# An encoder block on eight cores: x loaded as whole rows, q0 gathered inside u's last k, keys as one product, the last w_down columns as two blocks

## The chip, the cores and the metric

The kernel runs on the 8 cores of one Trainium2 chip. Each core computes 64 of the 512 tokens, with no exchange between cores. Every core reads all the weights. The time is that of the slowest core, in microseconds, for one launch.

## The reference, cut to what matters

```python
h = rms_norm(x, norm1_g)
proj = h @ w_in          # columns: u 1024, q 1024, k 128, v 128, gate_a 2048, gate_b 2048
y_a = s5_mixer(u, ...)   # a linear recurrence over the whole past, GELU, then z * sigmoid(z @ w_glu + b)
y_b = sink_window_attention(q, k, v, sinks)      # 16 heads of 64, keys: own and previous 64 tokens
merged = sigmoid(gate_a) * (y_a @ w_a) + sigmoid(gate_b) * (y_b @ w_b)
x = x + merged @ w_o
h2 = rms_norm(x, norm2_g)
x = x + (silu(h2 @ w_gate) * (h2 @ w_up)) @ w_down     # 5632 hidden columns
return rms_norm(x, normf_g)
```

D is 2048, everything is float32, and the sequence is 512 tokens.

## The kernel before

A core holds x for its own 64 tokens and for the 448 before them, transposed: 128 partitions, 16 k tiles, 512 tokens (`x_t`). u is needed for all 512 tokens, everything else for the own 64 (keys and values for 128).

**The u stage.** For each of the 16 k tiles, x and u's weight columns are split into a rounded high part and a low rest, and three products (high x high, high x low, low x high) of 128 rows and 512 columns are added into each of 8 PSUM banks (`TILES`). ScalarE makes the high parts (`xk_hi`, `wk_hi`), a square of x (`sq_one`) and a copy of 128 tokens (`xg`). VectorE makes the rests (`w_low`, `x_low`), adds the squares, and between them computes tables of powers. In SBUF an x row has the own 64 tokens first and the 448 earlier ones behind them, so SyncE loads each group of k tiles with two transfers (L401, L402). In the last k the tiles are finished one by one; behind tile 3 stand q0's first pair of units and the sums of squares (L1044 to L1048).

**The ring.** All other weights come as units of 1 MB (128 partitions x 2048 floats: 4 k tiles of 512 columns) into a ring of up to 19 slots, in the order in which TensorE uses them. SyncE issues them all. A unit waits until TensorE is done with the unit that had its slot (`units_done`), and from a0 on also until the third unit before it has landed (`FLIGHT`). A block of 1024 output columns takes two units at a time, one for each half of the columns of TensorE's array, and its 64 tokens are the stationary operand (L1003). A block is evicted by ScalarE to `g_sb`, turned by TensorE (L1235), and read from there.

**The order.** `ORDER` is a list written by hand, and each engine walks through it: q0, u_turn (u's own tokens turned, L1103), kv (keys L1091, values L1093), then the four gate blocks with the tables (`tab`, L1139), the past sums, the scans of the recurrence on VectorE (power1, scan, entry, fix) and the attention between them, then b0, b1, l0, a0, a1, o0, o1, 11 blocks F of the gate and up projections, and the w_down blocks d0 and d1 with 22 units each.

**The end.** d1 is evicted by VectorE in two halves of 256 columns for each half of the array. ScalarE squares each, VectorE makes `parts`, TensorE turns each half (`flip_half`) and sums the parts. Then come root, reciprocal, two products and two stores.

Of the kernel before, what the change touches and what calls it, by code (L numbers as in the profile page):

```python
# [16 lines left out]
F32 = mybir.dt.float32  # L17
# [5 lines left out]
P = 128  # L23
# [30 lines left out]
def chain(jobs):  # L54

    out = [jobs[0]]
    for a, b in zip(jobs, jobs[1:]):
# [5 lines left out]
DEPTH_OF = {"q": KT, "g": KT, "b": HT, "l": HT, "a": HT, "o": KT, "F": KT, "d": FT}  # L63
FFN = DFF // NB

ORDER = ["q0:0-1", "q0:1-4", "u_turn", "kv", "tab0", "g0:0-1", "turn q0", "past0", "tab1", "g0:1-2", "past1", "tab2", "g0:2-3", "past2", "tab3",
# [8 lines left out]
ORDER += [_ff[0], "norm2"] + _ff[1:4] + ["resid"] + _ff[4:] + [f"turn F{FFN - 1}"] + ["d0:0-11", "d1:0-1", "turn d0", "d1:1-4", "squares",  # L75
                                                                     "d1:4-11", "ends", "out"]
# [3 lines left out]
for _step in ORDER:  # L80
# [6 lines left out]
    for _i in range(*map(int, _part.split("-"))) if _part else range(2 if _job == "kv" else DEPTH_OF[_job[0]] // UK):  # L87
        for _side in range(1 if _job == "kv" else 2):
            INDEX[_job, _i, _side] = len(UNITS)
            UNITS.append((_job, _i, _side))  # L90


def weight_unit(job, i, side):
# [4 lines left out]
    if job[0] == "F":  # L98
        return "GU"[side], n * per + i
    return job[0], (2 * n + side) * per + i  # L100


def last_unit(job):

    return INDEX[job, DEPTH_OF[job[0]] // UK - 1, 1] + 1

# [62 lines left out]
def build(nc, x_t, weights, lam_p, b_p, c_p, vecs_p, sinks_p, ident_p, bias_p, u_s, out_t):  # L169
    with ExitStack() as ctx:  # L170
# [21 lines left out]
        wk_hi = [at(f"wk_hi{i}", [P, HALF], kb, F32R) for i, kb in enumerate((176.5, 170.5))]  # L192
        bs_t = at("bs_t", [P, GP, GC], 180.5)
# [153 lines left out]
        def quarter(tile, i):  # L347

            return tile[:, 8:16, :].rearrange("p (e i) t -> p e i t", e=2)[:, :, 2 * i:2 * i + 2, :]

        def turned_half(i):

            return turn[(BLOCK["d1"] + i) % 2][:, :].rearrange("p (e i t) -> p e i t", e=2, t=TOK)[:, :, 2 * i:2 * i + 2, :]
# [5 lines left out]
        def _(sp):  # L359
            def load(u):  # L360
# [27 lines left out]
                if u < len(UNITS) - 2:  # L388
                    sp.dma_start(ring[p][:, :], unit).then_inc(raw_here[p], 16)
                else:  # L390

                    for h in range(2):
                        part = slice(UNIT // 2 * h, UNIT // 2 * h + UNIT // 2)
                        sp.dma_start(ring[p][:, part], unit[:, part]
                                     ).then_inc(last_here[u - len(UNITS) + 2] if h else raw_here[p], 16)

            for g, (k0, n, _, _) in enumerate(GROUPS):
# [3 lines left out]
                sp.dma_start(x_raw[g][:, :, TOK:], x_t[:, k0:k0 + n, 0:T - TOK]).then_inc(x_here[g], 16)  # L401
                sp.dma_start(x_raw[g][:, :, 0:TOK], x_t[:, k0:k0 + n, T - TOK:]).then_inc(x_here[g], 16)  # L402
# [69 lines left out]
        def _(act):  # L472
# [8 lines left out]
            for k in range(KT):  # L481
                g = GROUP_OF[k][0]
                act.wait_ge(x_here[g], 32)
# [3 lines left out]
                run(xk_hi[k % 2][:, :], x_of(x_raw, k), ACT.Copy, scale=vecs[:, k:k + 1]).then_inc(xhi_ready, 1)  # L487
# [11 lines left out]
                own_prev = x_of(x_raw, k).rearrange("p (b t) -> p b t", t=TOK)[:, ::-(T // TOK - 1), :]  # L499
                run(xg[:, :, k, :], own_prev, ACT.Copy, scale=vecs[:, k:k + 1]).then_inc(xg_ready, 1)  # L500
# [46 lines left out]
            for step in ORDER:  # L547
# [55 lines left out]
                elif step == "squares":  # L603
# [9 lines left out]
                elif step == "ends":  # L613
                    nb = BLOCK["d1"]
                    for i in range(2):
                        cols = slice(256 * i, 256 * i + 256)
                        act.wait_ge(g_ready, nb + 1 + i)
                        run(sq[:, 8 + 4 * i:12 + 4 * i, :].rearrange("p k t -> p (k t)"), g_sb[nb % 2][:, cols], ACT.Square, accum_out=den[:, 1 + i:2 + i]).then_inc(sq_ready, 1)
# [3 lines left out]
                elif kind == "turn":  # L622
                    job, n = rest, int(rest[1:])
                    if job != "d0":
                        evict_block(job)
# [692 lines left out]
```

## Time and profile before

| | |
|---|---|
| median of 3 runs | 740.82 us (728.38, 740.82, 757.17) |
| the profiled execution | 724.75 us, span of its slowest core (core 5) 722.9 us |
| spans of the 8 cores | 719.7 to 722.9 us, granted clock 0.873 to 0.912 |
| busy | TensorE 596.9 us (83%), VectorE 200.6 (28%), ScalarE 107.6 (15%), GpSimd 22.6 (3%) |
| moved by DMA | 236.63 MB, mean 327 GB/s |

The span runs from the first to the last instruction of the core; the time of the same execution is 1.85 us longer. TensorE's busy time is counted from records of pipelined products, so 83% doesn't mean that it works at its peak.

### The profile page before, as it was taken

The page shows a single profiled execution, that of the slowest core. Times are in us where ns is not written, and L with a number is a line of the kernel's source. Part 1 is how long each engine was busy: PE and PEld are TensorE (multiplying, and loading weights), DVE is VectorE, ACT ScalarE, POOL GpSimd, SP SyncE. Part 2 cuts the span into 40 slices and gives each one's busy share as a digit, 9 for nine tenths or more (in the row PEclk, how much of TensorE's full clock was granted, in tenths as well). Part 3 has the DMA queues.
Part 4 walks back from the last instruction along what each step waited for, and adds up shares of the span by engine and source line. Part 5 has one row for each costly group of instructions (what it writes and reads, how often), then busy time and mean ns, then how long its engine had stood idle before and what let it go on. Part 6 is the DMA issues. An engine that isn't in the chain of part 4 may idle for free.

```text
span 722.9 us, 7485 instructions; the slowest of 8 cores (719.7 to 722.9 us)
## 1 busy us (share of the span) xinstructions
PE 596.9 (83%) x3029; PEld 271.2 (38%) x3029; DVE 200.6 (28%) x421; ACT 107.6 (15%) x196; POOL 22.6 (3%) x35
## 2 busy tenths in 40 slices
PE   9999999999969378999997788766776767677675
PEld 7888856544434122333242222222222222222221
DVE  4997510499999711010100000000000000000002
ACT  5544441143121010010110000000000000001000
POOL 0000002023010000000000000000000000000000
PEclk9999999999989789888788778998889899989999
DMA  7999999999999999999999999999999999999994
GB/s 220 289 294 347 342 310 329 341 341 342 342 327 301 328 325 338 343 343 340 342 341 340 336 342 341 347 334 339 335 345 347 335 345 336 346 334 345 336 343 143
DMA packets 44753, 236.63 MB, mean 327 GB/s; under 512 B 6416, under 2 KB 15760, under 8 KB 17968
## 3 DMA queue, kind: packets, MB, share of 16 engines
q1 hardware_dynamic: 43648, 233.85, 96.1%
q10 hardware_dynamic: 864, 1.72, 0.8%
q0 software_dynamic: 208, 0.59, 0.4%
q8 instruction: 24, 0.39, 0.3%
q14 instruction: 9, 0.07, 0.0%
HBM read 235.56 MB, written 0.52 MB: 327 GB/s over the span
## 4 chain that ended last, share of the span: by engine, by line
DMA 48%; PE 36%; DVE 13%; issue 1%; SPq 1%; ACT 1%; DVEq 0%; ACTq 0%
PE acc L1003 20%; DMA ring<-w_d 19%; DMA ring<-w_U 13%; DMA ring<-w_G 13%; PE side L982 5%; DVE tmp L148 3%; PE turn L982 3%; PE acc L982 3%; DVE own L149 2%; DMA w_raw<-w_u 2%; DVE own L151 2%; DMA bias<-bias_p 2%; PE turn L1235 1%; DVE power L337 1%; DVE b_tmp L338 1%
## 5 line engine op out<-in xcount | busy, mean ns | idle before, releaser
L1003 PE MATMUL acc<-ring,xg 128*64 128x512 f32 x1024 | 269.7, 678 | 49.6 <-DMA ring<-w_U 49.1
L1003 PEld LDWEIGHTS acc<-ring,xg 128*64 128x64 f32 x1024 | 84.0, 153 | 214.2 <-issue 213.2
L1003 PE MATMUL acc<-ring,m_t 128*64 128x512 f32 x352 | 92.0, 669 | 38.9 <-DMA ring<-w_d 37.4
L951 DVE SCALAR_TENSOR_TENSOR s_c<-s_b,turn 128x256 f32<-128x256 f32 x11 | 4.6, 421 | 230.4 <-ACT s_b L642 230.4
L1003 PEld LDWEIGHTS acc<-ring,m_t 128*64 128x64 f32 x352 | 30.9, 151 | 97.9 <-issue 96.2
L1003 PE MATMUL acc<-ring,mrg 128*64 128x512 f32 x128 | 33.1, 683 | 1.5 <-DVE mrg L941 1.5
L545 ACT ACTIVATE g_sb<-acc,col 128x512 f32<-128x512 f32 x11 | 7.6, 689 | 154.6 <-PE acc L1003 152.9
L697 DVE TENSOR_TENSOR w_low<-w_raw,wk_hi 128x1024 fp32r<-128x1024 f32 x16 | 19.6, 1225 | 19.0 <-ACT wk_hi L495 16.3
L982 PE MATMUL side<-wk_hi,xk_hi 128*128 128x512 f32 x64 | 20.3, 393 | 0.2 <-ACT wk_hi L495 0.2
L982 PE MATMUL side<-w_low,xk_hi 128*128 128x512 f32 x64 | 20.1, 391 | 0.1
L982 PE MATMUL side<-wk_hi,x_low 128*128 128x512 f32 x64 | 20.0, 389 | 0.0
L1235 PEld LDWEIGHTS turn<-ident,g_sb 128*128 128x128 f32 x96 | 10.4, 144 | 23.9 <-issue 17.3
L917 DVE SCALAR_TENSOR_TENSOR g_sb<-acc,resid 128x512 f32<-128x512 f32 x1 | 0.7, 692 | 65.5 <-PE acc L1003 65.5
L1235 PE MATMUL turn<-ident,g_sb 128*128 128x128 f32 x96 | 16.4, 296 | 2.9 <-ACT g_sb L545 2.9
L1003 PEld LDWEIGHTS acc<-ring,mrg 128*64 128x64 f32 x128 | 10.1, 153 | 22.8 <-issue 21.0
L1003 PE MATMUL acc<-ring,ya 128*64 128x512 f32 x64 | 15.9, 654 | 2.2 <-DVE ya L933 2.2
L896 DVE SCALAR_TENSOR_TENSOR g_sb<-acc,resid 128x256 f32<-128x256 f32 x2 | 0.8, 418 | 58.8 <-PE acc L1003 58.8
L487 ACT ACTIVATE xk_hi<-x_raw,vecs 128x512 fp32r<-128x512 f32 x16 | 11.6, 724 | 35.3 <-PE side L982 35.2
L495 ACT ACTIVATE wk_hi<-w_raw 128x1024 fp32r<-128x1024 f32 x15 | 15.8, 1050 | 4.3 <-DMA w_raw<-w_u 4.3
L1003 PE MATMUL acc<-ring,yb 128*64 128x512 f32 x64 | 14.4, 597 | 0.7 <-ACT yb L599 0.7
L148 DVE TENSOR_TENSOR tmp<-tmp,a_dup 128x512 f32<-128x512 f32 (+1 forms) x30 | 14.2, 473 | 0.9
L149 DVE TENSOR_TENSOR own<-own,tmp 128x256 f32<-128x256 f32 x30 | 13.7, 456 | 1.0
(225 smaller groups left out, 533.6 us busy)
## 6 DMA issues: line engine op xcount, KB each, us to landing
ring<-w_G SPq DMA_DIRECT2D x44, 1024.0 KB, 9.1
ring<-w_U SPq DMA_DIRECT2D x44, 1024.0 KB, 9.2
ring<-w_d SPq DMA_DIRECT2D x42, 1024.0 KB, 9.3
ring<-w_g SPq DMA_DIRECT2D x32, 1024.0 KB, 13.7
ring<-w_o SPq DMA_DIRECT2D x16, 1024.0 KB, 9.2
ring<-w_q SPq DMA_DIRECT2D x8, 1024.0 KB, 19.5
ring<-w_b SPq DMA_DIRECT2D x8, 1024.0 KB, 16.7
ring<-w_a SPq DMA_DIRECT2D x8, 1024.0 KB, 9.1
```

What stands on the lines that cost most here:

```text
L148: mine(v.tensor_tensor(t, prev.unsqueeze(2).to_broadcast(shape), a.unsqueeze(1).to_broadcast(shape), ALU.mult))
L149: mine(v.tensor_tensor(into, cur, t[:, :, 0], ALU.add))
L151: return v.tensor_tensor(by_part, by_part, t[:, :, 1].rearrange("p n (r g) -> p n r g", r=2)[:, :, ::-1, :], ALU.add)
L337: mine.count(v.tensor_tensor(power[:, gs, :, new], power[:, gs, :, old], a_re, ALU.mult))
L338: mine(v.tensor_tensor(t, power[:, gs, :, old], a_im, ALU.mult))
L487: run(xk_hi[k % 2][:, :], x_of(x_raw, k), ACT.Copy, scale=vecs[:, k:k + 1]).then_inc(xhi_ready, 1)
L495: run(w_hi, w_of(w_raw, k), ACT.Copy).then_inc(whi_ready, 1)
L545: run(g_sb[nb % 2][:, :], acc[nb % 2][:, :], ACT.Copy, scale=scale).then_inc(g_ready, 1)
L697: v.tensor_tensor(w_of(w_low, k), w_of(w_raw, k), wk_hi[k % 2][:, :].bitcast(F32).rearrange("p (c n) -> p c n", n=P), ALU.subtract).then_i ...
L982: return mm(u_bank[i][:, :], x, w, start=start, stop=stop)
L1003: ins = mm(acc[nb % 2][rows, :], still[job[0]][:, k, :], k_tiles(ring[PLACE[u]], NB)[:, j, :], start=k == 0, stop=k == kt - 1)
L1235: ins = flip(turned_into[:, i], g_sb[nb % 2][:, P * i:P * i + P], ident[:, :])
```

## The change

x_t's rows are loaded in their own order, one transfer for each group. xk_hi keeps the own tokens ahead of the others, so ScalarE writes it with two instructions (448 and 64 columns); tile 0 of the low part gets a buffer of its own, `x_lo0`, so VectorE writes the rest with two as well (128 and 384). q0 is finished inside u's last k, behind the sums of squares and ahead of tiles 4 to 7, and kv is moved ahead of u_turn. The keys are one product of 128 rows for each k tile in place of two of 64. d1's 1024 columns become two blocks of 512, s2 and s3, in turn: a unit of s holds both halves of its block, 256 columns each, and the last unit comes in three parts (k tiles 0 and 1, then 2, then 3). The order of the weights' bytes is otherwise the same, 210 units.

```diff
-ORDER = ["q0:0-1", "q0:1-4", "u_turn", "kv", "tab0", ...
+ORDER = ["q0:0-4", "kv", "u_turn", "tab0", ...
-... ["d0:0-11", "d1:0-1", "turn d0", "d1:1-4", "squares", "d1:4-11", "ends", "out"]
+ORDER += ["d0:0-11", "s2:0-2", "turn d0", "s2:2-6", "squares d0", "s2:6-11", "s3:0-2", "turn s2", "s3:2-6", "squares s2",
+          "s3:6-11", "turn s3", "out"]
...
-                if u < len(UNITS) - 2:
+                if u < len(UNITS) - 1:
                     sp.dma_start(ring[p][:, :], unit).then_inc(raw_here[p], 16)
                 else:
+                    sp.dma_start(ring[p][:, 0:2 * NB], unit[:, 0:2 * NB]).then_inc(raw_here[p], 16)
                     for h in range(2):
-                        part = slice(UNIT // 2 * h, UNIT // 2 * h + UNIT // 2)
-                        sp.dma_start(ring[p][:, part], unit[:, part]
-                                     ).then_inc(last_here[u - len(UNITS) + 2] if h else raw_here[p], 16)
+                        part = slice((2 + h) * NB, (3 + h) * NB)
+                        sp.dma_start(ring[p][:, part], unit[:, part]).then_inc(last_here[h], 16)
...
-                sp.dma_start(x_raw[g][:, :, TOK:], x_t[:, k0:k0 + n, 0:T - TOK]).then_inc(x_here[g], 16)
-                sp.dma_start(x_raw[g][:, :, 0:TOK], x_t[:, k0:k0 + n, T - TOK:]).then_inc(x_here[g], 16)
+                sp.dma_start(x_raw[g][:, :, :], x_t[:, k0:k0 + n, :]).then_inc(x_here[g], 16)
...
-                run(xk_hi[k % 2][:, :], x_of(x_raw, k), ACT.Copy, scale=vecs[:, k:k + 1]).then_inc(xhi_ready, 1)
+                run(xk_hi[k % 2][:, TOK:], x_of(x_raw, k)[:, 0:T - TOK], ACT.Copy, scale=vecs[:, k:k + 1])
+                run(xk_hi[k % 2][:, 0:TOK], x_of(x_raw, k)[:, T - TOK:], ACT.Copy, scale=vecs[:, k:k + 1]).then_inc(xhi_ready, 1)
...
-                v.scalar_tensor_tensor(x_of(x_low, k), x_of(x_raw, k), vecs[:, k:k + 1],
-                                       xk_hi[k % 2][:, :].bitcast(F32), ALU.mult, ALU.subtract).then_inc(xlo_ready, 1)
+                hi = xk_hi[k % 2][:, :].bitcast(F32)
+                v.scalar_tensor_tensor(x_lo0[k % 2][:, :].rearrange("p (b t) -> p b t", t=TOK),
+                                       x_of(x_raw, k).rearrange("p (b t) -> p b t", t=TOK)[:, ::-(T // TOK - 1), :],
+                                       vecs[:, k:k + 1], hi[:, 0:P].rearrange("p (b t) -> p b t", t=TOK), ALU.mult, ALU.subtract)
+                v.scalar_tensor_tensor(x_of(x_low, k)[:, TOK:T - TOK], x_of(x_raw, k)[:, TOK:T - TOK], vecs[:, k:k + 1],
+                                       hi[:, P:], ALU.mult, ALU.subtract).then_inc(xlo_ready, 1)
...
                             ins.then_inc(ssq_done, 1)
+                            stream("q0", 1, 4)
...
-                                if i == 0:
-                                    ins = mm(out_[rows, 0:KEYS], w[:, k, rows], xg[:, :, k, :], **flags)
+                            if i == 0:
+                                ins = mm(out_[:, 0:KEYS], w[:, k], xg[:, :, k, :], **flags)
+                                continue
...
+                        if us[-1] == len(UNITS) - 1 and j >= UK // 2:
+                            pe.wait_ge(last_here[j - UK // 2], 16)
...
+                            else:
+                                w = k_tiles(ring[PLACE[us[0]]], NB)[:, j, NB // 2 * e:NB // 2 * e + NB // 2]
+                                ins = mm(acc[nb % 2][rows, 0:NB // 2], still[job[0]][:, k, :], w, **flags)
-                    ins.then_inc(units_done, 2)
+                    ins.then_inc(units_done, len(us))
```

## Rows read from the trace of the kernel before

**Rows 1.** The page's slices (40 equal parts of the span, in tenths) and its DMA total.

```profile
DMA  7999999999999999999999999999999999999994
...
DMA packets 44753, 236.63 MB, mean 327 GB/s; under 512 B 6416, under 2 KB 15760, under 8 KB 17968
```

**Rows 2.** The chain that ended last, by line, on the page.

```profile
PE acc L1003 20%; DMA ring<-w_d 19%; DMA ring<-w_U 13%; DMA ring<-w_G 13%; PE side L982 5%; DVE tmp L148 3%; PE turn L982 3%; PE acc L982 3%; DVE own L149 2%; DMA w_raw<-w_u 2%; DVE own L151 2%; DMA bias<-bias_p 2%; PE turn L1235 1%; DVE power L337 1%; DVE b_tmp L338 1%
```

**Rows 3.** Windows: stretch, busy time and instructions by engine, granted clock, DMA share, GB/s.

```profile
10.00:60.00 50.00, 49.79 (x218) 40.65 (x219) 43.15 (x92) 25.27 (x42) 0.00 (x0) 1.00 0.99 298
60.00:90.00 30.00, 30.00 (x134) 24.86 (x133) 19.09 (x26) 13.17 (x22) 0.00 (x0) 1.00 1.01 346
300.00:700.00 400.00, 312.07 (x1185) 106.50 (x1182) 15.32 (x36) 20.40 (x35) 0.00 (x0) 0.85 1.00 341
...
242.00:250.00 8.00, 2.17 (x53) 2.20 (x57) 5.34 (x11) 0.00 (x0) 0.00 (x0) 0.51 1.02 341
```

**Rows 4.** The same view, from 104 to 108 us.

```profile
104.00:108.00 4.00, 4.00 (x22) 1.42 (x20) 0.00 (x0) 2.56 (x5) 0.00 (x0) 1.00 0.72 256
```

**Rows 5.** The timeline of SyncE: start, duration, line, transfer, count.

```profile
1.18 0.42 SPq L402 DMA_DIRECT2D x_raw<-x_t  x1
...
97.09 0.85 SPq L389 DMA_DIRECT2D ring<-w_g  x2
...
105.90 0.80 SPq L389 DMA_DIRECT2D ring<-w_g  x2
```

**Rows 6.** The chain in order of time, 96 to 127 us: start, length, what.

```profile
99.41 0.80 PE turn L982 x3
...
102.28 10.45 PE acc L1003 x48
...
113.81 3.65 PE side L1091 x64
...
120.95 1.02 PE side L1139 x8
```

**Rows 7.** Groups by line and shape, 0 to 92 us: count, busy us, mean ns, idle.

```profile
L703 DVE SCALAR_TENSOR_TENSOR x_low<-x_raw,vecs,xk_hi 128x512 fp32r<-128x512 f32 x16 | 11.9, 745 | 0.0
L487 ACT ACTIVATE xk_hi<-x_raw,vecs 128x512 fp32r<-128x512 f32 x16 | 11.6, 724 | 35.3 <-PE side L982 35.2 <-DMA vecs<-vecs_p 0.2
...
L500 ACT ACTIVATE xg<-x_raw,vecs 128x128 f32<-128x128 f32 x16 | 6.2, 390 | 0.0
...
L668 DVE SCALAR_TENSOR_TENSOR lam<-lam 128x32 f32<-128x32 f32 x3 | 0.6, 191 | 0.1
```

**Rows 8.** The timelines of VectorE and TensorE in the u stage, k = 4.

```profile
30.27 1.23 DVE L697 TENSOR_TENSOR w_low<-w_raw,wk_hi 128x1024 fp32r<-128x1024 f32 x1
...
32.56 0.39 PE L982 MATMUL side<-w_low,xk_hi 128*128 128x512 f32 x1
```

**Rows 9.** The chain from 700 us; then the last unit's last issue (704.58 us), to landing.

```profile
704.20 7.57 DMA ring<-w_d
...
711.91 3.67 PE acc L1003 x16
...
716.60 0.25 DVE parts L900
...
717.41 0.45 PE side L1066 x2
...
ring<-w_d SPq DMA_DIRECT2D x1, 512.0 KB, 8.5
```

**Rows 10.** Issues near 160.98 and 105.90 (median us to landing); SyncE and TensorE near 260.

```profile
ring<-w_g SPq DMA_DIRECT2D x1, 1024.0 KB, 9.0
...
ring<-w_g SPq DMA_DIRECT2D x1, 1024.0 KB, 6.8
...
264.54 0.33 SPq L389 DMA_DIRECT2D ring<-w_o  x1
...
256.48 4.15 PE L1003 MATMUL acc<-ring,zz 128*64 128x512 f32 x12
```

## What I expect of the change, and why

> **What bounds the kernel now.** I first read the slices of the page [rows 1]: from the second on, the DMA share is 9 tenths in every one but the last. 236.63 MB pass at a mean of 327 GB/s, and 236.63 MB at the steady 341 GB/s of [rows 3] would take 694 us of the 722.9. So the kernel is one long transfer with a head, a few weak places and a tail, and an edit is worth what it takes from those. The chain by line [rows 2] agrees for the second half: it is a ring transfer nearly everywhere from 380 us on, and TensorE, then VectorE, before that. A chain of compute in the first half does not mean that compute sets the time: there the ring is ahead, and TensorE's time matters only where SyncE waits for a slot so long that the queue runs dry.
>
> Three places are not at the steady rate. (a) From 10 to 60 us the share is 0.99 but the rate 298 GB/s; when x and u's columns are in, from 60 to 90 us, it is 346 [rows 3]. The engines are full of pieces that move less per unit of time. (b) Around 106 us the share falls to 0.72 over 4 us at 256 GB/s [rows 4]. The first 16 units have filled the ring, and SyncE may issue only when q0 frees slots: two units at 97.09 (q0's first pair), the next two at 105.90 [rows 5], since TensorE does the squares and u's tiles 4 to 7 in between [rows 6]. (c) The tail: the last part but one of the last unit lands at 704.20 + 7.57 = 711.77, the last at about 704.6 + 8.5 = 713.0, and the span ends at 722.9, 9.9 us later [rows 9].
>
> **x as whole rows.** x is 512 tokens x 2048 x 4 B = 4.19 MB; it now goes as pieces of 1792 B and 256 B, 2048 of each, and then as 2048 B or more. Bounds: nothing, if the pieces were not what slows (a), and the whole shortfall of (a), 50 us x (341 - 298)/341 = 6.3 us, if x alone made it. u's columns, 8.39 MB in pieces of 512 to 2048 B, stay as they are, so I give x its share by bytes: 6.3 x 4.19/12.58 = 2.1 us. One issue of 0.42 us stands ahead of the first weight transfer and goes [rows 5]: 0.4 us more. DMA side: 2.5 us.
>
> The Trainium skill (DMA: Bandwidth & Descriptors, Specifications) asks for pieces of at least 512 B for line rate. By that rule the 1792 B pieces are at full rate already, and only the 0.52 MB in 256 B pieces can gain; if they run at half rate they lose 0.52 MB/341 GB/s = 1.5 us, an estimate by that page. The window of [rows 3] is below its later rate by more than those pieces could explain, so the two differ by 0.6 us here and nothing is decided by it.
>
> The price is work on ScalarE and VectorE. ScalarE copies 512 columns in 0.726 us and 128 in 0.390, so 0.875 ns a column and 0.28 fixed: xk_hi in 448 + 64 columns costs 0.67 + 0.33 = 1.00, 0.28 more for each k. VectorE's x_low takes 0.745 for 512 columns and 0.191 for 32, so 128 + 384 columns cost 0.30 + 0.60, 0.15 more [rows 7]. VectorE is busy 43.15 of 50 us from 10 to 60 [rows 3]. Its tightest place is k = 4: w_low ends at 30.27 + 1.23 = 31.50 and TensorE takes it at 32.56 [rows 8]. Four k of 0.15 eat 0.6 of that 1.06 us, so I cost the split at nothing; with that cover gone it would be up to 0.15 a k over the few k in question, under 1 us. ScalarE is busy half the time. TensorE's own start gains: the first weights land 0.4 us earlier, and a little of its waits for the first three k can go. I take 0.5 us earlier for TensorE at the end of u, bounds 0 and 1.1 (the 0.6 us more that the first 2 MB would come earlier).
>
> **All of q0 inside the last k.** No product is added or removed. The stretch from q0's first pair (97.09) to tab0 is now squares 2.3, u's tiles 2.87, q0's three pairs 10.45, u_turn 1.08, kv 7.14 and becomes squares, q0 10.45, tiles 2.87, kv, u_turn [rows 6]. The pair that frees the third and fourth slot ends at 99.41 + 3.5 = 102.9, where it now ends at 105.9: 3.0 us earlier, and with TensorE's own 0.5, 3.5. What waits behind: ScalarE's evictions of tiles 4 to 7 come 10 us later, and u_turn needs them, but kv's 7 us now stand in between. kv moved ahead of u_turn gives VectorE its keys, and GpSimd its two copies of them, 1 us earlier. From tab0 on TensorE is where it was.
>
> So the DMA stream gets 2.5 us ahead before 97 and would lose nothing at 106: the low stretch there is worth 4 x (341 - 256)/341 = 1.0 us. That is 3.5 us in all. The other limit is the slot: the new transfer can't start over 3.5 us earlier, as the pair ends only so much earlier. Both give 3.5.
>
> Is it given back? SyncE next runs closest just before 161 us, where its transfer lands 9.0 us after issue; the one issued at 105.90 into an almost empty queue took 6.8 [rows 10]. So 2.2 us of queue lie ahead there for a lead over TensorE of 3.0: up to 0.8 us could be lost, which I leave to the bound, as the queue is never empty at that point. From the a units on each issue waits for the third transfer before it, so the queue sets its own pace. The closest slot there is o0's sixth unit, issued at 264.54, which needs l0's first pair, done at 256.48 + 4.15 = 260.6 [rows 10]: 3.9 us of room for the same lead. It holds, by 0.9 us. Gain of the stream: **3.5 us**, bounds 0.5 (x gives nothing and only half the stall goes) and 4.1 (the slot).
>
> **Keys as one product of 128 rows.** 64 records of half-width products take 3.65 us, 57 ns each [rows 6], two halves at a time, so 114 for a pair. The other form is not in the trace for this shape; the nearest full-width rows of 128 columns are the table transposes, 8 in 1.02 us, 128 ns each [rows 6]. 32 records then cost 3.4 us (were 7 of the pair's 114 ns the price of the second record) to 4.1 us (at the 128 ns of a turn); I take 3.8, 0.1 more than now, on TensorE between 110 and 120 us, with the DMA queue as cover as above.
>
> **The last w_down columns as two blocks.** The bytes are the same: 22 units of 1 MB, one block after the other. A unit now holds 256 columns for each half of the array, 8 products of 256 columns. A pair of units with 512 columns takes 3.67 us in 16 records [rows 9]; half the columns make a unit 1.8 us (bounds 1.8, and 3.67 if a record's time did not fall with its columns, which the 57 ns of the 128-column records speaks against). A transfer takes about 3.07 us (1.049 MB at 341 GB/s), so TensorE keeps waiting for DMA. At the end all 16 records stand after 711.77, until 715.58. Then the last landing (713.0) frees only the last k tile: 4 records, 0.45 us, and a start of 0.15. TensorE ends at 713.7 in today's time, 1.9 us earlier (bounds 1.0, if the earlier parts land together with the last, and 2.2).
>
> Behind that, today, the two halves of the block follow one another through eviction, square and parts: the first half has its parts at 716.60 + 0.25 = 716.85, but the sum waits for the second's and starts at 717.41 [rows 9]. With one block of 256 columns left there is no second: 0.5 us less, and root, reciprocal, products and stores stay. The turns and squares of d0 and s2 lie beside transfers. Tail: **2.4 us**, bounds 1.4 and 2.8.
>
> **Sum.** 3.5 + 2.4 = 5.9 us off the profiled execution: span 722.9 to 717.0, its time 724.75 to 718.9, a ratio of 0.9919. The three runs shown have 728.38, 740.82 and 757.17, so the profiled one lies below them all. I carry the ratio to the median: 740.82 x 0.9919 = 734.8.
>
> **Rivals.**
> 1. The head's gain is given back (0.25). The x pieces are not what slows the first 60 us, or the lead is lost against a slot at 161 or 264.5 us. For it: the 298 GB/s stretch holds twice as many bytes of u's columns, whose pieces stay; the room at 264.5 is only 0.9 us. Against it: the lowest piece sizes are x's own. The stream gains 1 us, the tail 2.4: 3.4 us, span 719.5, ratio 0.9953, 737.3.
> 2. Slower: TensorE's clock in the last two blocks (0.06). Today TensorE has granted clock 0.85 from 300 to 700 us while busy 312 of 400 [rows 3]. The new blocks break its work into 1.8 us with 1.3 us of waiting, in place of 3.6 and 2.5. If the clock fell to its lower level of 1.2 GHz, a unit would take 3.6 us, over its transfer's 3.07; the point from which it decides is a granted clock of 0.58. Over 22 units TensorE would end 21 x 0.53 + 3.0 = 14 us after its time above: span 731, 8 us slower, ratio 1.011, 749. For it: the clock is 0.51 from 242 to 250 us, where TensorE does little [rows 3]. Against: the busy share stays, the waits get shorter, and a TensorE that falls behind waits no more.
> The Trainium skill (TensorE: Matmul & The Clock Gate, HAM oscillation) tells of just this: groups of products with a transfer's wait between them each start at the lower clock. By that rule this rival's 8 us would be paid; the granted 0.85 over today's waits of 2.5 us does not follow it so far.
> 3. More than forecast (0.12): the first transfers, whose share is low until 10 us, start markedly better with fewer pieces, and TensorE with them, so that the slot's limit moves too. 2.5 us more: span 714.5, ratio 0.9884, 732.2.
> 4. The edit does not reach what it says, as when VectorE becomes the bound in u's k = 3 to 8 (0.05): 0.15 a k beyond its slack, and 1 to 2 us of the head go. Inside rival 1's time.
>
> Forecast 0.52. No case reaches 2%, 14.8 us, which is also about the least that a measurement of this kernel can tell from no change. What chance the outer classes have comes from the spread of the runs, 728 to 757 for one kernel: faster 0.10, same 0.84, slower 0.06. The range: the least run with the best case and its bounds, 728.38 - 9 = 719, to the median with rival 2, 749.
>
> **What would show it.** From 10 to 60 us a rate of 310 GB/s or more, and the last u columns in before 51 us; no window of low share near 106 us; SyncE issues at about 96.6 and 102.4; L1091's successor at 3.4 to 4.1 us; a landing of the last unit near 709.5; TensorE's last records ending 0.6 us after it, and 7.5 us from the last landing to the end of the span, where it is now 9.9. Wrong it would be made by a rate in 10 to 60 us that stays under 300, by a new low share at 160, 225 or 265 us, or by a granted clock under 0.6 in the last 65 us.

## The result, and the profile after

The changed kernel took 736.92 us (median of 4 runs, 736.16 to 738.21) and the kernel before 735.86 us (4 runs, 728.38 to 757.17). The ratio of the compared runs is **1.0089, 95% interval 1.0064 to 1.0113**: within 2%, but slower, where 0.9919 was forecast. The ratios leave out runs in which a whole die (cores 0 to 3 or 4 to 7) was disturbed, so this one isn't the quotient of the two medians. The profiled execution took 736.16 us, with a span of 734.3 us on its slowest core (core 3).

The page of core 3, in slices and in sum, and its chain by line, against [rows 1, 2]:

```profile
DMA  8999999877999999999999999999999999999994
...
DMA packets 41554, 236.65 MB, mean 322 GB/s; under 512 B 4240, under 2 KB 11536, under 8 KB 14512
```

```profile
DMA ring<-w_U 19%; DMA ring<-w_d 19%; DMA ring<-w_G 16%; PE acc L1009 16%; PE side L987 6%; PE turn L987 3%; PE acc L987 3%; DVE tmp L156 2%; DMA w_raw<-w_u 1%; PE side L1142 1%; PE side L1131 1%; DVE own L159 1%; PE side L1156 1%; DVE own L157 1%; PE turn L1236 1%
```

There are 4224 packets fewer under 2 KB, and yet 8, 7 and 7 tenths in the 8th to 10th slice (129 to 184 us, 18.4 us each), where before had 9 throughout; TensorE's products of the ring (L1009) are still on the chain. To find the reason, look at the cores. The view gives span and mean granted clock of each.

```profile
core 0: 723.1 us, clock 0.875
...
core 2: 733.8 us, clock 0.879
core 3: 734.3 us, clock 0.880
...
core 5: 722.0 us, clock 0.879
core 6: 721.5 us, clock 0.919
core 7: 724.8 us, clock 0.918
```

One pair of neighbours, 2 and 3, is 10 us late; the other six are at 721.5 to 724.8 us, where before's eight were at 719.7 to 722.9 (that profile isn't of one of the four runs above, so a distance of 2 us between the two can be that of the launch). The other three runs have two or three such pairs each, so 8 of 16 in all. The mean clock doesn't show why, so ask by stretch. The windows of core 3 (stretch, busy time and count by engine, granted clock, DMA share, GB/s):

```profile
10.00:60.00 50.00, 49.66 (x218) 40.49 (x217) 43.97 (x101) 26.68 (x52) 0.00 (x0) 1.00 1.02 311
...
130.00:150.00 20.00, 20.00 (x171) 10.45 (x171) 7.72 (x12) 3.85 (x7) 0.04 (x1) 0.81 0.90 283
150.00:170.00 20.00, 20.00 (x176) 9.40 (x174) 17.94 (x34) 7.92 (x13) 4.42 (x4) 0.81 0.75 252
170.00:190.00 20.00, 20.00 (x96) 7.62 (x94) 16.58 (x35) 6.37 (x12) 6.27 (x10) 0.81 0.78 247
```

```profile
100.00:104.00 4.00, 4.00 (x22) 1.43 (x20) 1.79 (x4) 1.94 (x3) 0.00 (x0) 0.99 0.98 371
104.00:108.00 4.00, 4.00 (x18) 1.17 (x16) 0.00 (x0) 0.00 (x0) 0.00 (x0) 0.81 0.91 274
```

and of core 5, which got through undisturbed:

```profile
10.00:60.00 50.00, 48.51 (x214) 39.83 (x213) 43.73 (x100) 25.77 (x51) 0.00 (x0) 1.00 1.00 316
...
130.00:150.00 20.00, 20.00 (x237) 10.79 (x234) 10.86 (x28) 5.23 (x8) 0.00 (x0) 1.00 0.99 339
150.00:170.00 20.00, 20.00 (x123) 8.14 (x124) 19.45 (x27) 8.54 (x18) 9.77 (x12) 1.00 0.94 316
170.00:190.00 20.00, 18.86 (x163) 9.31 (x160) 18.39 (x53) 4.22 (x9) 1.40 (x3) 1.00 1.00 332
```

```profile
96.00:100.00 4.00, 4.00 (x32) 2.56 (x30) 0.16 (x1) 0.00 (x0) 0.00 (x0) 1.00 0.27 86
...
104.00:108.00 4.00, 4.00 (x22) 1.36 (x20) 0.00 (x0) 0.00 (x0) 0.00 (x0) 1.00 1.02 369
```

The kernel before has on its core 5, 20 us each:

```profile
150.00:170.00 20.00, 20.00 (x123) 7.91 (x124) 19.48 (x26) 9.01 (x18) 10.35 (x13) 1.00 1.00 340
170.00:190.00 20.00, 18.85 (x180) 9.70 (x178) 18.39 (x53) 3.76 (x7) 0.85 (x2) 1.00 0.99 342
```

The 298 GB/s of [rows 3] became 311 and 316. The low stretch of [rows 4] is gone at 104 us, but core 5 has a lower one 8 us earlier (share 0.27). And on core 3 the granted clock falls at 104 us to 0.81, between TensorE's two levels of 1.2 and 2.4 GHz, and stays there until 262 us, but for 0.50 from 231 to 237 us. From 130 to 190 us it then moves 283, 252 and 247 GB/s: 20 x (58 + 89 + 94)/341 = 14.1 us lost against the steady 341, where core 5 loses 20 x (2 + 25 + 9)/341 = 2.1. The difference, 12.0 us, is nearly all of the distance between them (734.3 - 722.0 = 12.3). The chain of core 3 says who is late (start, length, what):

```profile
99.14 11.71 PE acc L1009 x48
...
114.22 4.26 PE side L1093 x32
125.28 4.36 PE acc L1009 x16
```

against core 5:

```profile
99.80 10.45 PE acc L1009 x48
...
113.22 3.57 PE side L1093 x32
...
122.54 3.58 PE acc L1009 x16
```

and from 140 to 200 us core 3's chain holds nothing but TensorE, with 4.36 us for each pair of units. What SyncE waited for, in total, times and longest, shows it again; core 3:

```profile
SPq L391 <- PE acc L1009: 130.4, 26, 21.0
```

and core 5:

```profile
SPq L391 <- PE acc L1009: 104.2, 21, 20.9
```

L391 is the wait for a slot. Core 5's issues that answer to [rows 5]:

```profile
97.59 0.80 SPq L391 DMA_DIRECT2D ring<-w_g  x2
...
103.42 0.80 SPq L391 DMA_DIRECT2D ring<-w_g  x2
```

In the tail, core 5's last unit (issues by timeline, then the chain):

```profile
704.38 0.33 SPq L394 DMA_DIRECT2D ring<-w_d  x1
704.76 1.22 SPq L397 DMA_DIRECT2D ring<-w_d  x2
...
712.81 1.97 PE acc L1013 x16
...
714.81 0.44 DVE g_sb L911
...
716.12 0.45 PE side L1078 x2
```

answers to [rows 9]: 16 records in 1.97 us, where they took 3.67, and one eviction, square and parts between them and the sum. From the last landing to the end of the span it is 8.0 us in the mean of the eight cores, and was 10.3.

### The profile page after: what moved, and what is told of

It is laid out like the page before. It is cut to its first block, busy times and chain, and to the rows that moved or that the text cites. A ratio compares the mean times of both kernels' runs of the same rounds, so it can differ in the third digit from the quotient of the medians.

```text
span 734.3 us, 7794 instructions; the slowest of 8 cores (721.5 to 734.3 us)
## 1 busy us (share of the span) xinstructions
PE 609.8 (83%) x3175; PEld 286.7 (39%) x3175; DVE 202.9 (28%) x437; ACT 111.0 (15%) x212; POOL 22.1 (3%) x35
## 4 chain that ended last, share of the span: by engine, by line
DMA 55%; PE 35%; DVE 7%; issue 1%; ACT 1%; SPq 0%; DVEq 0%
DMA ring<-w_U 19%; DMA ring<-w_d 19%; DMA ring<-w_G 16%; PE acc L1009 16%; PE side L987 6%; PE turn L987 3%; PE acc L987 3%; DVE tmp L156 2%; DMA w_raw<-w_u 1%; PE side L1142 1%; PE side L1131 1%; DVE own L159 1%; PE side L1156 1%; DVE own L157 1%; PE turn L1236 1%
## 5 line engine op out<-in xcount | busy, mean ns | idle before, releaser
L1009 PE MATMUL acc<-ring,xg 128*64 128x512 f32 x1024 | 272.6, 685 | 49.5 <-DMA ring<-w_U 49.1
L1009 PEld LDWEIGHTS acc<-ring,xg 128*64 128x64 f32 x1024 | 84.1, 153 | 214.2 <-issue 213.0
L1013 PE MATMUL acc<-ring,m_t 128*64 128x256 f32 x352 | 44.3, 396 | 22.7 <-DMA ring<-w_d 22.7
L1009 PE MATMUL acc<-ring,m_t 128*64 128x512 f32 x176 | 45.0, 657 | 21.0 <-DMA ring<-w_d 19.5
L1013 PEld LDWEIGHTS acc<-ring,m_t 128*64 128x64 f32 x352 | 24.7, 141 | 41.4 <-DMA ring<-w_d 29.0
L1009 PE MATMUL acc<-ring,mrg 128*64 128x512 f32 x128 | 34.1, 700 | 1.5 <-DVE mrg L939 1.5
L911 DVE SCALAR_TENSOR_TENSOR g_sb<-acc,resid 128x256 f32<-128x256 f32 (+1 forms) x3 | 1.5, 514 | 120.1 <-PE acc L1009 64.7
L1009 PEld LDWEIGHTS acc<-ring,m_t 128*64 128x64 f32 x176 | 15.1, 150 | 50.3 <-issue 48.6
L1236 PE MATMUL turn<-ident,g_sb 128*128 128x128 f32 x100 | 18.0, 305 | 3.4 <-ACT g_sb L547 2.9
L1009 PEld LDWEIGHTS acc<-ring,mrg 128*64 128x64 f32 x128 | 10.3, 157 | 23.6 <-issue 21.9
L1009 PE MATMUL acc<-ring,yb 128*64 128x512 f32 x64 | 17.5, 704 | 0.7 <-ACT yb L601 0.7
L1009 PE MATMUL acc<-ring,ya 128*64 128x512 f32 x64 | 16.1, 663 | 2.2 <-DVE ya L931 2.2
L488 ACT ACTIVATE xk_hi<-x_raw,vecs 128x448 fp32r<-128x448 f32 x16 | 10.7, 669 | 33.5 <-PE side L987 33.0
```

The source lines that it names most:

```text
L488: run(xk_hi[k % 2][:, TOK:], x_of(x_raw, k)[:, 0:T - TOK], ACT.Copy, scale=vecs[:, k:k + 1])
L1009: ins = mm(acc[nb % 2][rows, :], still[job[0]][:, k, :], k_tiles(ring[PLACE[us[e]]], NB)[:, j, :], **flags)
L1013: ins = mm(acc[nb % 2][rows, 0:NB // 2], still[job[0]][:, k, :], w, **flags)
L1236: ins = flip(turned_into[:, i], g_sb[nb % 2][:, P * i:P * i + P], ident[:, :])
```

## The experiments

Each kernel ran beside the kernel before on one chip; the chips differ in their level (before's median was 727 to 742 us), so only ratios and distances within a chip are used. Besides the ratio I count **late pairs**: the larger span of two neighbouring cores (0 and 1, 2 and 3, ...) in every run, late when more than 4.5 and up to 16 us above the median pair of before on that chip. The **base** is the mean of the pairs under that, against before's. Pairs more than 16 us up are neither late nor in the base. Most ratios below have intervals that contain 1.000, so the argument rests on the counts of pairs, the bases and the traces.

**One part at a time.** Each takes one part of the change to the kernel before.

q0_alone:
```diff
-ORDER = ["q0:0-1", "q0:1-4", "u_turn", "kv", ...
+ORDER = ["q0:0-4", "kv", "u_turn", ...
                             ins.then_inc(ssq_done, 1)
+                            stream("q0", 1, 4)
```


> The kernel before with q0 finished inside u's last k and kv ahead of u_turn, nothing else. Theory 1 (dense TensorE): the change loses because three more pairs of products stand without a light stretch behind u, and TensorE's granted clock then goes to 0.81 at about 104 us on one or more pairs of neighbouring cores; this kernel should show it: one pair of cores at 731 to 736 us with DMA shares under 0.8 from 150 to 190 us, the other cores at 719 to 723, ratio 1.005 to 1.015. Theory 2 (chance): the lower clock from 104 us on comes to any kernel in some runs, the kernel before too, and this one is at 0.995 to 1.000 when compared like with like. Theory 3 (x's extra instructions make the first stage dense): no pair at 0.81 before 190 us here, 0.995 to 1.000.

Measured: 1.0037 (0.998 to 1.0094), 17 of 44 pairs late where before has 11 of 124 on that chip; base -0.2 us (+-0.6). The profile was to show the stretch, and it doesn't: no pair of this one execution fell before 292 us. What its late pairs ran at is seen only in the kernels below.

x_alone (x_t in one transfer a group, the split of xk_hi and x_low with it):
```diff
-                sp.dma_start(x_raw[g][:, :, TOK:], x_t[:, k0:k0 + n, 0:T - TOK]).then_inc(x_here[g], 16)
-                sp.dma_start(x_raw[g][:, :, 0:TOK], x_t[:, k0:k0 + n, T - TOK:]).then_inc(x_here[g], 16)
+                sp.dma_start(x_raw[g][:, :, :], x_t[:, k0:k0 + n, :]).then_inc(x_here[g], 16)
```


> The kernel before with x as whole rows (and the split copies on ScalarE and VectorE that go with it), nothing else. All theories: 310 to 316 GB/s from 10 to 60 us where it was 298, some 2 us ahead. Theory 1: no pair of cores at the lower clock before 190 us; the 2 us are partly lost at the slot of q0's first pair near 98 us, ratio 0.997 to 1.000. Theory 2: as often at the lower clock as any other. Theory 3: a pair of cores at 0.81 from 104 us, 731 to 736 us, ratio 1.005 to 1.015.

Measured: 0.9994 (0.9957 to 1.0031), 3 of 40 late, base +0.3 (+-0.6).

s_alone (the last w_down columns as two blocks):
```diff
-... ["d0:0-11", "d1:0-1", "turn d0", "d1:1-4", "squares", "d1:4-11", "ends", "out"]
+ORDER += ["d0:0-11", "s2:0-2", "turn d0", "s2:2-6", "squares d0", "s2:6-11", "s3:0-2", ...
```


> The kernel before with the last w_down columns as two blocks of 512 in turn, nothing else. My prediction: 2.4 us less in the tail, ratio 0.997. What the changed kernel's trace says of it instead: the three parts of the last unit land nearly together, so TensorE's last 16 records (1.97 us) all stand behind the first part, and the tail from the last landing is about 0.7 to 1.5 us shorter, ratio 0.998 to 0.999. Theory 1 and 3: no lower clock before 190 us. Theory 2: as often as any other.

Measured: **0.9942** (0.9891 to 0.9993), 2 of 40 late, base -2.4 (+-0.6): what the prediction had, and not the 0.7 to 1.5 expected here.

keys_alone:
```diff
+                            if i == 0:
+                                ins = mm(out_[:, 0:KEYS], w[:, k], xg[:, :, k, :], **flags)
+                                continue
```


> The kernel before with the keys as one product of 128 rows for each k tile. Theory 1 and 3: 32 records in 3.57 us where 64 took 3.65; no lower clock before 190 us; ratio 0.999 to 1.001. Theory 2: the lower clock as often as in any other. If full-height products are what costs the clock, a pair of cores at 0.81 from about 120 us and 1.005 or more.

Measured: 0.9964 (0.9918 to 1.0009), 3 of 44 late, base -0.1 (+-0.6). What follows: the tail's 2.4 us are real, and of the four parts only q0's move brings late pairs.

**Which half of q0's move, and its other side.**

all_but_q0: the whole change without `stream("q0", 1, 4)` and with the old head of ORDER.

> All of the change but q0's move: x as whole rows, keys of 128 rows, the last w_down columns as two blocks, and kv and u_turn in their old order. Theory 1 (q0's three pairs standing right behind the squares raise the odds that a neighbouring pair of cores gets its stretch of granted clock 0.81 from about 104 us on, where it costs some 9 us): pairs without that stretch at about 724.5 us, as with the whole change, at most 0.15 of the pairs over 731, ratio 0.994. Rival (x, keys or their sum with the tail do it too): 0.3 or more of the pairs over 731, ratio 1.00 or above. Rival (chance of this chip): the same odds as for the other kernels of this call.

Measured: 0.9974 (0.994 to 1.0009), 2 of 40 late, base -1.6 (+-0.7).

q0_kv_behind:
```diff
+ORDER = ["q0:0-4", "u_turn", "kv", ...
+                            stream("q0", 1, 4)
```


> q0 inside the last k, but u_turn ahead of kv as before. Theory 1: what decides is the dense work behind the squares, so about 0.4 of the pairs over 731, and a ratio of 1.002 to 1.008. Rival (kv's products right behind u's last tiles are what lowers the clock): 0.15 of the pairs, ratio 1.000.

Measured: median 737.31 us of 4 runs, before 726.61 of 25 (1.015, from too few runs for an interval); **12 of 16 pairs late**, base -0.1. In the profile three pairs have the 0.81 stretch from 103 or 104 us.

kv_ahead:
```diff
+ORDER = ["q0:0-1", "q0:1-4", "kv", "u_turn", ...
```


> Only kv ahead of u_turn; q0 stays as before. Theory 1: 0.10 to 0.15 of the pairs over 731, ratio 1.000. Rival (kv's place does it): about 0.4 of the pairs, ratio 1.002 to 1.008.

Measured: 1.0011 (0.9968 to 1.0055), 2 of 40 late, base +0.1. One pair of its profile fell at 127 us, with a span of 732, and moved 261 and 280 GB/s from 150 to 170 us: a fall with another start costs the same. kv's place has nothing to do with the falls at 104.

q0_dense: q0_alone, with all four pairs ahead of the squares.
```diff
-                            stream("q0", 0, 1)
+                            stream("q0", 0, 4)
                             pe.wait_ge(ones_ready, 1)
```


> q0's move, and the squares behind all four of its pairs and no longer between the first and the second, so that TensorE has 14 us of q0 at a stretch and no light products before it. Theory 1 in its narrow form (any long dense stretch after about 97 us raises the odds): 0.4 or more of the pairs over 731. If instead the light stretch of the squares with what follows it is what sets the clock's count going, the odds go back to 0.15 and the ratio to 1.000.

Measured: 0.9977 (0.9938 to 1.0016), **1 of 40 late**, base -0.3. My theory in its narrow form fell: 13.88 us of q0's products in one piece do nothing. What q0_alone has and q0_dense has not is that the squares, light products with 64 columns or one, have q0's pairs right behind them. q0_dense's core 5, by the chain:

```profile
92.91 13.88 PE acc L1003 x64
```

**The order of squares and q0.**

whole_again: the changed kernel on another chip.

> The whole change once more, on another chip and beside its variants. Theory (squares, then q0's three pairs at once, bring the 0.81 stretch at about 104 us): 0.4 to 0.7 of the pairs of cores 7 us or more above the kernel's usual pair, a ratio of 1.005 to 1.012. Rival (the result was that chip's or that hour's): 0.15 of the pairs or fewer, ratio 0.995.

Measured: 1.0026 (0.9991 to 1.0061), 16 of 48 late, base -2.4 (+-1.3). So the ratio is lower than expected and isn't clear of 1.000; a third of the pairs are late where 0.4 to 0.7 were expected. In its profile one pair fell at 104 us and one at 127.

whole_squares_behind: the changed kernel with `stream("q0", 0, 4)` ahead of the squares.

> The whole change, but the squares stand behind all four of q0's pairs, not between the first and the second. Theory (light squares followed by q0 bring the stretch): at most 0.10 of the pairs high, base as all_but_q0 (1.6 to 2.4 us under before's), ratio 0.995 to 0.998. Rival (x, keys and tail together with q0 inside the last k do it, wherever the squares stand): 0.4 of the pairs, ratio 1.005 or more.

Measured: 0.9978 (0.9944 to 1.0011), 2 of 48 late, base -2.0 (+-1.1). Two pairs of its profile fell to 0.81 at 114 and 128 us all the same, with spans of 738 us, 5 above this kernel's other pairs. That is 2.5 above before's median pair, so the count doesn't take them as late.

q0_squares_first: q0_alone with the squares first.
```diff
-                            pe.wait_ge(xg_ready, KT)
-                            stream("q0", 0, 1)
...
                             ins.then_inc(ssq_done, 1)
+                            pe.wait_ge(xg_ready, KT)
+                            stream("q0", 0, 4)
```


> q0 alone, with the squares ahead of all four of its pairs: the same 14 us of q0 at a stretch as in q0_dense, only the squares stand on the other side. Theory (light, then q0 at once): 0.4 or more of the pairs high, ratio 1.003 to 1.01. Rival (q0_dense was quiet because its products have no gap, not because of where the squares stand): 0.05 to 0.15 of the pairs, ratio 1.000.

Measured: **1.0111** (1.0063 to 1.0159), 12 of 16 late, and in the profile all eight cores fell at 99 to 101 us. Its core 5, by the chain and by windows:

```profile
95.11 0.98 PE side L1046 x8
96.09 16.00 PE acc L1003 x64
```

```profile
96.00:100.00 4.00, 4.00 (x21) 1.42 (x23) 2.23 (x5) 2.26 (x4) 0.00 (x0) 1.00 0.99 330
100.00:104.00 4.00, 4.00 (x18) 1.23 (x16) 0.00 (x0) 0.00 (x0) 0.00 (x0) 0.83 0.99 313
...
150.00:170.00 20.00, 20.00 (x176) 9.36 (x174) 16.80 (x33) 7.90 (x13) 4.43 (x4) 0.81 0.77 248
170.00:190.00 20.00, 20.00 (x98) 7.69 (x96) 17.73 (x36) 6.37 (x12) 6.27 (x10) 0.81 0.79 255
```

The same products as in q0_dense, the other way round: 16.00 us in place of 13.88.

q0_one_behind: `stream("q0", 1, 2)` behind the squares, q0's last two pairs behind u's tiles.

> q0 alone, with only its second pair right behind the squares; u's tiles 4 to 7 follow, then its last two pairs. If one pair of 3.5 us behind the squares is enough: about 0.4 of the pairs high, ratio 1.003 or more. If it takes all 10.5 us, or what follows the squares by 5 us or more: 0.05 to 0.15 of the pairs, ratio 1.000.

Measured: 1.0029 (0.9985 to 1.0072), 12 of 40 late, where before has 10 of 116 on that chip; two pairs of the profile fell at 103 and 104 us. One pair of 3.5 us behind the squares is enough.

**Is it the slots?** Both kernels leave out 15 of the 16 k tiles of kv's products, so keys and values aren't the reference's.
```diff
-                        for k in range(KT):
+                        for k in range(1):
-                                rows, flags = slice(64 * e, 64 * e + 64), dict(start=k == 0, stop=k == KT - 1)
+                                rows, flags = slice(64 * e, 64 * e + 64), dict(start=True, stop=True)
```
stretch_no_kv, on q0_squares_first:

> q0_squares_first (all eight cores had the 0.81 stretch from 100 us on, 1.0111) with only the first k tile of each half of kv's products; the other 15 are left out, so keys and values are not the reference's. Theory (the stretch costs because TensorE frees the slots too late): TensorE gets back 6.6 us at full clock, 8.1 at 0.81, ahead of the slots of 120 to 210 us, so nearly all of the loss goes: ratio 1.000 to 1.003, with the stretch still there in the trace. Rival (the lower clock costs somewhere else, or comes with slower transfers): ratio stays 1.008 to 1.012. Rival (kv's products are what sets the stretch off): the stretch is gone.

before_no_kv, on the kernel before:

> The kernel before with the same 15 of 16 k tiles of kv's products left out (keys and values not the reference's). Theory: without the stretch the queue is nearly full from 110 to 210 us, so room on TensorE is worth 0 to 1 us: ratio 0.998 to 1.000. If the head is bound by TensorE's slots also without the stretch, the ratio is 0.993 or less.

Measured: stretch_no_kv **1.0034** (1.0015 to 1.0053), 8 of 40 late, base +1.1; before_no_kv **0.9993** (0.9974 to 1.0013), none of 40 late, base -0.3. In stretch_no_kv the stretch is still there on all eight cores, from 99 or 100 us. Windows of its core 1:

```profile
150.00:170.00 20.00, 20.00 (x102) 7.59 (x100) 19.48 (x25) 7.00 (x13) 8.62 (x11) 0.81 0.89 293
170.00:190.00 20.00, 20.00 (x125) 8.85 (x122) 13.90 (x40) 5.33 (x10) 2.08 (x4) 0.81 0.95 311
```

and of before_no_kv's core 3:

```profile
150.00:170.00 20.00, 20.00 (x120) 8.17 (x118) 19.24 (x29) 8.03 (x16) 9.50 (x12) 1.00 1.00 338
```

As the mean of eight cores, q0_squares_first moves 253 and 254 GB/s in these two windows, which is 10.3 us short of 341; stretch_no_kv moves 305 and 300, which is 4.5 us short; before_no_kv moves 342 and 341. So the same 6.6 us of TensorE give back more than half of the shortfall where the clock is low, and nothing measurable where it isn't. The ratios agree (1.0111 and 1.0034), but they are of two chips, so their distance is rough. So the low clock costs through TensorE's pace, which decides when slots come free; what was expected was 1.000 to 1.003, so the cost was a little larger than this piece of TensorE.

**Earlier place, one piece, or right behind?**

squares_late: the kernel before with only its squares moved, from behind q0's first pair to behind u's tile 7, right ahead of q0's other three.

> The kernel before with its squares moved behind u's tiles 4 to 7, so that q0's last three pairs follow them at once, at their old time. Theory (light products with q0's pairs right behind them bring the stretch): 0.4 or more of the pairs of cores 5 us or more above the usual one, the 0.81 stretch from 104 to 107 us in the trace, ratio 1.004 to 1.012. Rival (it is q0's earlier place, or all of q0 in one piece): under 0.15 of the pairs, ratio 1.000.

Measured: median 736.31 us of 4 runs, before 727.14 of 13 (1.013, from too few runs for an interval); 6 of 16 late, where before has 4 of 52 on that chip; base -0.6. One pair of the profile fell, and later than anywhere above, as the squares stand later. Core 0's chain and windows:

```profile
102.17 0.98 PE side L1048 x8
103.15 11.79 PE acc L1003 x48
```

```profile
104.00:108.00 4.00, 4.00 (x22) 1.35 (x20) 1.81 (x4) 2.84 (x5) 0.00 (x0) 0.98 0.61 221
108.00:112.00 4.00, 4.00 (x18) 1.25 (x16) 0.00 (x0) 2.31 (x4) 0.00 (x0) 0.81 0.69 229
```

q0_behind_tiles: squares, u's tiles 4 to 7, then q0's four pairs.

> Squares, then u's tiles 4 to 7 (2.9 us), then q0's four pairs in one piece, none of them ahead. Theory: the tiles between keep the stretch away as in the kernel before, under 0.15 of the pairs high for that reason; the ring's first slot comes 3 us later than before, so the base may rise by 0 to 3 us: ratio 1.000 to 1.004. Rival (q0's 14 us in one piece anywhere behind the squares bring it): 0.5 or more of the pairs high, the stretch in most cores from 104 to 107 us on, ratio 1.008 or more.

Measured: 1.0051 (1.001 to 1.0091), 2 of 40 late, base +1.4. The first slot is asked for at 101.5 us (96.4 before, means of eight cores), 5 us later where 3 were expected; that the base comes from it wasn't tried. No core of its profile fell before 291 us.

**The better version.** tail_again is s_alone and all_but_q0_again is all_but_q0, on one other chip.

> Only the last w_down columns as two blocks, on another chip: 2.4 us off the base as in s_alone, ratio 0.994 to 0.997.

> Everything but q0's move. x and the keys gave nothing measurable alone, so the same as tail_again, 0.994 to 0.997; if x's early lead is worth anything at the end, up to 2 us less than tail_again.

Measured: tail_again **0.9958** (0.9943 to 0.9973), base -2.5, none of 40 late; all_but_q0_again 0.9992 (0.9968 to 1.0015), base -1.7, 1 of 40 late. The second is above what was expected. The tail's two blocks alone beat the kernel before on both chips, and the changed kernel, whose ratios are 1.0089 and 1.0026. With x and the keys on top the base is 0.8 us higher on this chip; with +-0.6 and +-0.7 that isn't clear of noise, and stays open.

**Together.** In the seven sets of runs with a pair of q0 right behind the squares (after, whole_again, q0_alone, q0_kv_behind, q0_squares_first, q0_one_behind, squares_late) 83 of 196 pairs are late (for after, late is 731 us and more); in the ten others with all their products, 18 of 412; in before, 28 of 516 on the five chips where its pairs were recorded. By the traces: of the first group's profiles and stretch_no_kv's, 16 of 32 pairs fell to 0.81 between 99 and 108 us; in the other twelve profiles, before's among them, none of 48. Falls from 109 to 190 us come without that neighbour too: at 127 us in kv_ahead, at 114 and 128 in whole_squares_behind, at 150 in s_alone, and at 127 in whole_again. Up to 190 us the counts are 17 of 32 and 4 of 48. Four of these five falls are in kernels with kv ahead of u_turn, none in one with the old order of the two between 109 and 149 us; whether that order matters there wasn't tried. The one at 114 us stands 5 us behind the squares' end as well, with u's tiles right behind them.

## Why the prediction was wrong, step by step

**x as whole rows, 2.1 us of rate and 0.4 of start: right in size, lost on the way.** The chips differ in rate too, so kernels of one chip are compared, as means of the eight cores. From 10 to 60 us x_alone has 312 GB/s, s_alone and keys_alone 295, 50 x 17/341 = 2.5 us, and unit 8 landed at 80.0 where it landed at 81.5 and 81.6. The split cost what was worked out, 0.67 + 0.33 and 0.60 us, in core 5's groups of the changed kernel, against [rows 7]:

```profile
L488 ACT ACTIVATE xk_hi<-x_raw,vecs 128x448 fp32r<-128x448 f32 x16 | 10.7, 668 | 33.5 <-PE side L987 33.1 <-DMA x_raw<-x_t 0.3 <-DMA vecs<-vecs_p 0.2
L489 ACT ACTIVATE xk_hi<-x_raw,vecs 128x64 fp32r<-128x64 f32 x16 | 5.3, 333 | 0.0
```

```profile
L707 DVE SCALAR_TENSOR_TENSOR x_low<-x_raw,vecs,xk_hi 128x384 fp32r<-128x384 f32 x16 | 9.8, 613 | 0.0
```

**TensorE's own 0.5 us at the end of u: 0.4 at most.** The first slot is asked for at 96.3 in x_alone and at 96.4 to 96.7 in the three kernels without whole rows on that chip; core 5 of the changed kernel has 97.59, where 96.6 was forecast and before had 97.09. The data is there sooner, but TensorE hardly is. So the lead meets two fixed dates: in x_alone the rate from 96 to 110 us is 267 GB/s, where s_alone and keys_alone have 315 and 316, 14 x 48/341 = 2.0 us of the 2.5.

**q0 inside the last k, 3.0 us: right up to the slot, and held nowhere.** The third slot is asked for at 103.2 us in the changed kernel (six undisturbed cores) and at 105.6 before; alone, q0's move lifts the rate from 96 to 110 us from 315 and 316 (s_alone, keys_alone) to 332 GB/s, 0.7 us. In the changed kernel core 5 shows what both together do: the ring is filled sooner, and the queue runs dry from 96 to 100 us (0.27) in place of 104 to 108.

**"It holds, by 0.9": the step that failed for the head.** On an undisturbed core TensorE is where it was from tab0 on (I wrote this myself), and so are its slots: unit 26 is asked for at 125.3 before, 125.2 in x_alone, 125.9 after (six cores); unit 40 at 171.6, 171.5 and 172.2. I took 2.2 us of queue at 161 us as room and left up to 0.8 to the bound. From 150 to 170 and from 170 to 190 us before's eight cores move 343 and 340 GB/s, keys_alone's 340 and 342, q0_alone's 322 and 327, and the changed kernel's six undisturbed ones 320 and 324. That is 20 x (18 + 15)/341 = 1.9 us lost in q0_alone against keys_alone on the same chip, where it had gained 0.7. Of the 3.5 us nothing reached the end: bases of x_alone and q0_alone are +0.3 and -0.2. This was rival 1, to which I gave 0.25, in its mechanism; even its 1 us was too much. From 250 to 300 us x_alone and q0_alone have 319 and 316 GB/s, keys_alone and s_alone on that chip 320 and 325, so no clear loss is seen there.

**Keys, +0.1: the sign was wrong, nothing hung on it.** 32 records take 3.57 us on core 5, 112 ns each, where the 64 took 3.65 [rows 6]. So the pair's 114 ns held next to nothing for its second record, and the turn's 128 ns was the wrong neighbour.

**Tail, 2.4 us: right.** The bases of s_alone and tail_again are 2.4 and 2.5 us below before's. TensorE ends 0.7 us after the last landing on five of the eight cores, where 0.6 was worked out, and from the last landing to the end it is 8.0 us (mean) and 7.4 at best, where 7.5 was. The last landing at 709.5 didn't come, as the head's gain didn't; core 5 has 714.1.

**Rival 2, the clock: the right thing in the wrong place.** I asked whether new waits in the last two blocks would lower the clock. They don't. Core 3 of the changed kernel, then its core 5, which is in a stretch of 0.81 there:

```profile
655.00:712.00 57.00, 39.03 (x306) 21.59 (x308) 2.74 (x6) 2.72 (x6) 0.00 (x0) 1.00 1.00 342
```

```profile
655.00:712.00 57.00, 44.43 (x306) 23.52 (x308) 1.85 (x5) 0.51 (x2) 0.00 (x0) 0.82 1.00 333
```

Neither is near the 0.58 from which it would decide, and the DMA share is 1.00 on both. The Trainium skill's rule on groups with a transfer's wait between them (TensorE: Matmul & The Clock Gate, HAM oscillation) isn't tested by these windows: the waits here, about 1 us each (18.0 us idle on core 3, a transfer each 3.07 us), are shorter than those of the kernel that it is drawn from, so the prediction was wrong to say that by it the 8 us would be paid. What I never costed is q0's new neighbour. I checked who waits for whom when q0 moves, and not what TensorE does just before it.

**What the measured loss is.** The step that turned a gain into a loss is the one on q0's move: "No product is added or removed ... From tab0 on TensorE is where it was." It put the move's cost on TensorE at nothing. On core 3 q0's 48 records take 11.71 us and the first pair of g0 starts at 125.28, where core 5 has 10.45 and 122.54; unit 40 is asked for at 185.3, where the undisturbed cores have 172.2. The missed term is late pairs, some 10 us each. With 8 of 16 pairs late each of the four runs had at least one, and since the time is that of the slowest core, the rest's 2.4 us count for nothing. On another chip 16 of 48 were late and the ratio was 1.0026. On neither chip did the tail's gain show in the time. That TensorE's pace at 0.81 sets the slots is shown (stretch_no_kv against before_no_kv); that q0 right behind the squares makes the stretch much likelier is shown by moving either (q0_dense, q0_squares_first and, on only four runs, squares_late). Why the chip answers with 0.81 isn't, nor why only some pairs do. The Trainium skill (TensorE: Matmul & The Clock Gate, Seeing it yourself) tells of a peak-current limiter that takes a whole die to 13/16 of the clock, 0.8125, once three of its cores run dense products, and holds it while they do. The level agrees. The rest doesn't here: it is pairs of neighbours that fall, not the die (cores 2 and 3 of after at 104 us, 0 and 1 at 292), and they leave it again after some 160 us.

## What to carry to other kernels

In a kernel whose transfers wait for slots, a transfer that is earlier is worth nothing unless the engine that frees the slots is earlier too: before you book a lead, compare the dates of the next ten slots, not the depth of the queue at one of them. When a step of TensorE is moved, write down what stands right ahead of it: here light products followed at once by q0's made 4 pairs of 10 late, by a lower clock on neighbouring cores, and with 3 us of u's products between them it was 1 in 20, as in before. And read a run's cores before its median: a change that makes six cores faster and one pair late is measured as slower.

## What the runs showed of the hardware

- In every kernel, before included, pairs of neighbouring cores run at a granted clock of 0.81 for stretches of about 160 us, sometimes joined, and both cores enter within about 1 us of each other: in before's profile at 195, 292, 344 and 407 us, and in two of these pairs again later. After 290 us they cost nothing visible: from 300 to 700 us before's cores move 340 to 342 GB/s, with mean granted clocks of 0.81 to 0.88.
- When it follows the squares, the fall comes 4 to 5 us after their end: 96.1 and 100 us, 99.1 and 104, 103.15 and 108.
- Some cores showed a granted clock of 0.50, the lower level, for a few us from 98 to 101 us on, just behind the squares (cores 0, 1 and 7 of after, 4 and 6 of before); in the pairs that fell to 0.81 at 99 to 108 us no core did.
- 128 rows with 128 columns cost 112 ns a record in the keys, as much as two half products of 64 rows.
